# Head turns, splits and stores of the projection in another order, and attention's last three tiles' logits placed behind its outputs

## The edit

In the projection the rotated q and k are turned whole: four turns of two q heads each per block of 512 columns, and four of k, whose head is written twice side by side. The split into high and low parts is made behind the turn, from PSUM: ScalarE copies the high part, VectorE writes the low part, for q in two operations of 64 partitions that swap the halves. The turns of a block stand ahead of the step's product of the same block. The q store becomes four DMAs with runs of 512 bytes, and the pads are stored from the SyncE queue in an early step in place of ScalarE's near the end.

In attention the logits of the last three tiles are made behind the last outputs; the last two tiles' turns use the turn banks and all three tiles' logits the banks of the scores. The last norm is applied in two halves, logits start on the first half of the turned tokens, and the last tile's residual moves from VectorE to GpSimd. The diff, cut to its core (uses of changed arguments and removed helpers are left out):

```diff
...
         ada_raw = ring[0]
-        q_split = early[:, 1, :].bitcast(F32R).rearrange("p (h a n) -> p h a n", a=2, n=d.DH)
-        qt_out = early[:, 2, :].rearrange("p (h n) -> p h n", n=P)
+        qt_out = early[:, 1, :].bitcast(F32R).rearrange("p (a r n) -> p a r n", a=2, n=P)
...
-        k_split = late[:, 0:d.D].bitcast(F32R).rearrange("p (g a b n) -> p g a b n", a=2, b=2, n=d.DH)
-        kt_out = late[:, d.D:2 * d.D].rearrange("p (g a n) -> p g a n", a=2, n=P)
+        k_twice = late[:, 0:d.D // 2].rearrange("p (g b n) -> p g b n", b=2, n=d.DH)
+        kt_out = late[:, d.D:2 * d.D].bitcast(F32R).rearrange("p (g a n) -> p g a n", a=2, n=P)
...
+        def bank_of(t, n, b):
+            return ps_t[(n + b if is_latent(t) else t) % NB]
...
+            def store_pads():
+                sp.wait_ge(zeroed, 1)
...
+                if isinstance(s, int) and s == S0:
+                    store_pads()
...
-                    sp.wait_ge(moved, fills_before(t) + 2)
-                    sp.dma_start(scratch["kt"][:, :, :, bass.ds((lt + 1) * P, P)], kt_out).then_inc(k_stored, 16)
-                    sp.wait_ge(moved, fills_before(t) + 6)
-                    sp.dma_start(scratch["qt"][bass.ds(lt, 1)].rearrange("t p h n -> (t p) h n"),
-                                 qt_out).then_inc(q_stored, 16)
+                    sp.wait_ge(lo_done, block_count(t, 1))
+                    qt = scratch["qt"][bass.ds(lt, 1)].rearrange("t p (r a) n -> (t p) a r n", a=2)
+                    out_q = qt_out.bitcast(F32)
+                    for a in range(2):
+                        for side in range(2):
+                            rows = slice(side * d.DH, (side + 1) * d.DH)
+                            sp.dma_start(qt[rows, a ^ side], out_q[rows, a]).then_inc(q_stored, 16)
+                    sp.wait_ge(lo_done, block_count(t, 2))
+                    sp.dma_start(scratch["kt"][:, :, :, bass.ds((lt + 1) * P, P)], kt_out.bitcast(F32)).then_inc(k_stored, 16)
             run(sp, step, ahead=1)
...
                         heads = heads_of(n)
-                        pool.tensor_tensor(rot_a[:, heads, :], rot_a[:, heads, :], rot_b[:, heads, :],
-                                           ALU.add).then_inc(added, 1)
+                        to, left, right = rot_a[:, heads, :], rot_a[:, heads, :], rot_b[:, heads, :]
+                        if n == NBLK - 1:
+                            to, left, right = k_twice, copies(left, 2, 2), copies(right, 2, 2)
+                        pool.tensor_tensor(to, left, right, ALU.add).then_inc(added, 1)
...
-            def split_hi(t):
...
+            def split_hi(t, n, b):
+                if n not in blocks(t):
+                    return
+                bank = bank_of(t, n, b)
+                act.wait_ge(turned, block_count(t, n))
+                if n < NBLK - 1:
+                    wait(act, q_stored, 64 * (t - S0))
+                    act.activation(qt_out[:, 0, FILL * n:FILL * (n + 1), :], bank[:], ACT.Copy,
+                                   scale=d.DH ** -0.5).then_inc(hi_done, 1)
+                else:
                     if is_latent(t):
-                        wait(act, q_stored if is_q else k_stored, 16 * (t - S0))
-                    if is_q:
-                        dst, src = qt_out[:, h:h + FILL, :], bank[:]
-                    else:
-                        src = bank[:].rearrange("p (g s) n -> p g s n", s=2)
-                        dst = kt_out[:, h:h + 2] if is_latent(t) else k_ctx[:, h:h + 2, :, t * P:(t + 1) * P]
-                    act.activation(dst, src, ACT.Copy, scale=d.DH ** -0.5 if is_q else 1.0).then_inc(moved, 1)
+                        wait(act, k_stored, 16 * (t - S0))
+                    dst = kt_out[:, :, 0, :] if is_latent(t) else k_ctx[:, :, 0, t * P:(t + 1) * P]
+                    act.activation(dst, bank[:], ACT.Copy).then_inc(hi_done, 1)
...
                 if in_range(s - 2):
-                    split_hi(s - 2)
+                    split_hi(s - 2, 0, b)
...
                 if in_range(s - 2):
-                    move(s - 2, 0)
-                    move(s - 2, 1)
+                    split_hi(s - 2, 1, b)
+                    split_hi(s - 2, 2, b)
                 if in_range(s - 1):
                     split_v_hi(s - 1)
-                if in_range(s - 2):
-                    move(s - 2, 2)
...
-                if isinstance(s, int) and s == S1:
-                    store_pads()
...
-            def split_lo(t):
...
+            def split_lo(t, n, b):
+                if n not in blocks(t):
+                    return
+                bank = bank_of(t, n, b)
+                dve.wait_ge(hi_done, block_count(t, n))
+                if n < NBLK - 1:
+                    pairs = slice(FILL * n, FILL * (n + 1))
+                    for side in range(2):
+                        of, to = (slice(x * d.DH, (x + 1) * d.DH) for x in (side, 1 - side))
+                        last = dve.scalar_tensor_tensor(out=qt_out[to, 1, pairs, :], in0=bank[of], scalar=d.DH ** -0.5,
+                                                        in1=qt_out[of, 0, pairs, :].bitcast(F32),
+                                                        op0=ALU.mult, op1=ALU.subtract)
+                    last.then_inc(lo_done, 1)
+                else:
+                    hi, lo = ((kt_out[:, :, a, :] if is_latent(t) else k_ctx[:, :, a, t * P:(t + 1) * P]) for a in range(2))
+                    dve.tensor_tensor(lo, bank[:], hi.bitcast(F32), ALU.subtract).then_inc(lo_done, 1)
...
                 dve.wait_ge(projected, block_count(t, n))
-                wait(dve, hi_done, t)
-                wait(dve, lo_done, t)
+                if not isinstance(t, int) or t > S0:
+                    dve.wait_ge(turned, block_count(t - 1, n))
+                elif n == NBLK - 1:
+                    wait(dve, turned, t)
...
                 else:
-                    dve.tensor_copy(rot_a[:, heads, :], src).then_inc(rotated, 1)
+                    dve.tensor_copy(k_twice, copies(src, 2, 2)).then_inc(rotated, 1)
...
                     finish_mod(s - 2 - S0)
-                if in_range(s - 2):
-                    split_lo(s - 2)
                 for n in range(NBLK):
+                    if n != 1 and in_range(s - 2):
+                        split_lo(s - 2, n, b)
                     if in_range(t) and n in blocks(t):
                         rotate(t, n)
+                    if n == 0 and in_range(s - 2):
+                        split_lo(s - 2, 1, b)
                     if n == 1 and in_range(t) and is_latent(t):
...
-            def turn_heads(t, n):
...
+            def turn_heads(t, n, b):
+                if n not in blocks(t):
+                    return
+                pe.wait_ge(added, block_count(t, n))
+                wait(pe, lo_done, block_count(t, n) - NB)
+                bank = bank_of(t, n, b)
+                for i in range(FILL):
+                    if n < NBLK - 1:
+                        src = rot_a[:, 2 * (FILL * n + i):2 * (FILL * n + i + 1), :].rearrange("p h n -> p (h n)")
+                    else:
+                        src = k_twice[:, i].rearrange("p b n -> p (b n)")
+                    last = pe.transpose(bank[:, i, :], src, const["ident"][:])
+                last.then_inc(turned, 1)
...
                 for n in range(NBLK):
+                    if in_range(s - 2):
+                        turn_heads(s - 2, n, b)
                     if in_range(s - 1) and n in blocks(s - 1):
...
                         turn_x(s, b)
-                    if in_range(s - 2):
-                        turn_heads(s - 2, n)
                 if in_range(s - 1) and is_latent(s - 1):
...
+        def at_end(t, what):
+            return isinstance(t, int) and (t >= LAST - 1 or t == LAST - 2 and what != "X")
...
+        end_logits, end_turned = ps_s[0][0:d.E, 0:P], ps_s[1][:, 0:d.E]
...
                 if is_last(t):
+                    pool.wait_ge(t_done, NT + 1)
+                    pool.tensor_tensor(r_end, z_end, row_rg[:], ALU.mult).then_inc(scaled, 1)
+                    pool.wait_ge(scaled, 2 * t + 1)
+                    pool.tensor_tensor(r_end, r_end, row_rb[:], ALU.add).then_inc(r_done, 1)
                     return
...
+                bank = ps_t[half if at_end(t, "X") else BANK_OF[0, ("X", half)]]
+                act.activation(tt[:, 4 * half:4 * half + 4, :], bank[:], ACT.Copy).then_inc(tt_moved, 1)
...
+                wait(act, aff_done, t)
+                act.activation(lg_exp[:], src, ACT.Exp, bias=lg_max[:], accum_out=lg_sum[:]).then_inc(lg_expd, 1)
...
+                halves = (slice(0, BANK), slice(BANK, d.D)) if is_last(t) else (slice(0, d.D),)
+                for cols in halves:
+                    z_t = (z_end if is_last(t) else z)[:, cols]
+                    act.activation(z_t, z_t, ACT.Identity, scale=rstd[:], bias=shift_z[:]).then_inc(n_done, 1)
+            def finish_logits():
+                move_logits(LAST - 2, end_logits)
```

(171 more changed lines are left out.)

## What the kernel has to compute

```python
u = x * (1 + sc1) + sh1
q, k, v = split_qkv(u, w_qkv)
q = (apply_rope(q, cos, sin) * scale).reshape(bsz, n, N_KV_HEADS, GROUP, HEAD_DIM)
k = apply_rope(k, cos, sin)
...
p = jax.nn.softmax(jnp.concatenate([s_ctx, s_loc, sinks], axis=-1), axis=-1)
...
x = layer_norm(DEEPNORM_ALPHA * x + g1 * y, ln1_g[i], ln1_b[i])
t = x * (1 + sc2) + sh2
aff = jax.nn.softmax((t @ router).astype(jnp.float32), axis=-1)
gate, idx = lax.top_k(jnp.swapaxes(aff, 1, 2), cap)
```

## Where the time went without the edit

| what | value |
|---|---|
| median of three runs | 3505.19 us |
| the profiled execution | 3504.19 us |
| its span | 3502.2 us |
| TensorE busy in the span | 3338.7 us (95%) |
| granted clock, mean | 0.976 |
| a latent tile of the projection | 20.65 us |
| last ps_q product of the projection | 400.76 us |
| store of the last tile's qt issued | 416.71 us |
| first instruction of attention's queue | 421.05 us |
| last ps_y product of attention | 1190.98 us |
| store of the last affinities issued | 1210.62 us |
| next stage starts | 1212.54 us |

### Its profile

One profiled execution on the slowest core, in us unless ns is written; L12 is line 12 of the kernel. 1 busy time (PEld: TensorE's weight loads), 2 busy tenths in 40 slices (PEclk: granted clock), 3 DMA queues, 4 the chain that ended last, 5 costly groups with the idle time before them and its releaser, 6 DMA issues.

```text
span 3502.2 us, 48634 instructions
## 1 busy us (share of the span) xinstructions
PE 3338.7 (95%) x17136; PEld 2719.6 (78%) x17136; DVE 2030.1 (58%) x2366; ACT 1586.8 (45%) x2062; POOL 741.1 (21%) x651
## 2 busy tenths in 40 slices
PE   7999679999999769999999999999999999999996
PEld 4888557777777558888888888888888888888885
DVE  3655457777777555555555555555555555555766
ACT  3444266666666424434444344344344344443442
POOL 0111155555555300000000000000000000000656
PEclk9999889999999879999999999999999999999998
DMA  7455543333333345665656656656656556566773
GB/s 228 138 165 173 189 122 103 115 113 107 112 110 106 110 148 181 217 195 189 216 180 204 215 171 213 208 177 214 200 184 215 184 200 215 175 208 220 254 272 130
DMA packets 345320, 619.60 MB, mean 177 GB/s; under 512 B 18306, under 2 KB 113570, under 8 KB 343202
## 3 DMA queue, kind: packets, MB, share of 16 engines
q1 hardware_dynamic: 327876, 575.97, 48.9%
q0 software_dynamic: 10080, 36.97, 4.5%
q10 hardware_dynamic: 7296, 5.77, 0.5%
HBM read 544.59 MB, written 74.07 MB: 177 GB/s over the span
## 4 chain that ended last, share of the span: by engine, by line
PE 57%; DVE 2%; issue 2%; ACT 1%; POOL 1%; DMA 0%; POOLq 0%; ACTq 0%; DVEq 0%
PE ps_b L1958 28%; PE ps_a L1958 26%; PE ps_et L1899 2%; ACT w_hi L1326 1%; DVE w_lo L1329 1%; DVE hid L1839 1%; POOL rstd L1655 0%; PE ps_i L1889 0%; DVE stats L1786 0%; DMA xg<-tok_scr,index 0%; POOL tile L1661 0%; DMA spare<-res_scr,index_near 0%; POOL tile L1659 0%; POOL spare L1659 0%; POOL spare L1661 0%
## 5 line engine op out<-in xcount | busy, mean ns | idle before, releaser
L1329 DVE TENSOR_TENSOR w_lo<-raw,w_hi 128x2048 fp32r<-128x2048 f32 x384 | 898.8, 2341 | 955.8 <-ACT w_hi L1326 955.8
L1326 ACT ACTIVATE w_hi<-raw 128x2048 fp32r<-128x2048 f32 x384 | 735.8, 1916 | 1258.3 <-PE ps_a L1958 668.5
L1727 POOL DMA_INDIRECT res_scr<-y,index_out x30 | 68.2, 2272 | 1590.0 <-DVE y L1780 1471.8
L1958 PE MATMUL ps_b<-w_hi,xt_hi 128*128 128x512 f32 x1024 | 402.7, 393 | 0.0
L1958 PE MATMUL ps_a<-w_hi,xt_hi 128*128 128x512 f32 x1024 | 400.5, 391 | 0.0
L1958 PE MATMUL ps_b<-w_hi,xt_lo 128*128 128x512 f32 x1024 | 399.3, 390 | 0.0
L1958 PE MATMUL ps_b<-w_lo,xt_hi 128*128 128x512 f32 x1024 | 399.2, 390 | 0.0
L1958 PE MATMUL ps_a<-w_hi,xt_lo 128*128 128x512 f32 x1024 | 398.9, 390 | 0.0
L1958 PE MATMUL ps_a<-w_lo,xt_hi 128*128 128x512 f32 x1024 | 398.6, 389 | 0.0
L1052 DVE TENSOR_TENSOR pt_lo<-ps_pt,pt_hi 128x512 fp32r<-128x512 f32 x320 | 217.7, 685 | 115.1 <-ACT pt_hi L924 112.9
L917 ACT ACTIVATE prob<-ps_s,neg_max 128x641 f32<-128x641 f32 x256 | 202.9, 794 | 89.9 <-DVE neg_max L1038 88.3
(11 more groups left out here) (257 smaller groups left out, 6205.1 us busy)
## 6 DMA issues: line engine op xcount, KB each, us to landing
raw<-in_moe_w SPq DMA_DIRECT2D x192, 2048.0 KB, 8.0
k_in<-kt_scr SPq DMA_DIRECT2D x64, 384.0 KB, 4.1
first_ring<-in_ada_w SPq DMA_DIRECT2D x22, 1024.0 KB, 11.3
qt_scr<-first_ring SPq DMA_DIRECT2D x16, 1024.0 KB, 4.8
q_in<-qt_scr SPq DMA_DIRECT2D x64, 256.0 KB, 3.6
v_in<-v_scr SPq DMA_DIRECT2D x64, 192.0 KB, 3.4
kt_scr<-late SPq DMA_DIRECT2D x16, 512.0 KB, 3.6
xa_in<-in_x SPq DMA_DIRECT2D x16, 512.0 KB, 3.7
```

The lines of the kernel that those rows point to most:

```text
L1326: eng.activation(self.w_hi[b][:], src, ACT.Copy).then_inc(self.w_hi_done, 1)
L1329: eng.tensor_tensor(self.w_lo[b][:], src, self.w_hi[b][:].bitcast(F32), ALU.subtract).then_inc(self.w_lo_done, 1)
L1727: pool.indirect_dma_start(scratch["res"], bass.IndirectOffsetOnAxis(ap=index_out[s][:], axis=0), y[:, s, :], None, compute_op=ALU.add).the ...
L1958: last = pe.matmul(acc[:, s, :], x[:, k0 + k, rows], w[b][:, k, :], start=(first and k == 0 and i == 0), stop=(stop and k == KH - 1 and i ...
```

## Forecast, written ahead of the run

In the projection TensorE was taken to wait for ada_sum, at 20.95 us a tile. The sum was 3505 + 4.5 - 6 - 6 = 3497.5, some tenths less for the context tiles: 3497 us, range 3479 to 3504 us.

## Measured

About level: a run takes 0.14% less time than it did.

| what | before | after |
|---|---|---|
| median, twenty runs each | 3504.94 us | 3499.69 us |
| lowest to highest | 3503.38 to 3506.13 us | 3497.35 to 3502.24 us |
| span of the profiled execution | 3502.2 us | 3498.6 us |
| first to last ps_m | 93.17 to 401.96 us | 90.53 to 409.29 us |
| first instruction of attention's queue | 421.05 us | 424.30 us |

The ratio is 0.9986, with an interval of 0.9979 to 0.9992: 5.2 us faster. The two profiled spans differ by 3.6 us. Before the first ps_m, 2.6 us are gained; the steady part of the projection loses 10.0; its drain gains 4.1 (last ps_m to attention: 19.09 us, then 15.01); attention gains 6.4 (791.49, then 785.12); the experts' part differs by 0.5.

What follows compares the result with a forecast made beforehand.

Steps and rivals of the forecast that it cites:

- the wait for VectorE in the projection: Projection tiles: TensorE waits for ada_sum, which ends 0.8 us later behind the q low parts; 20.95 us a tile, not 19.4.
- the term of attention's end: Attention's end: with free banks and the norm in halves, the last affinities leave 6 us earlier; the last turns had waited 5.10 us.
- The tiles' loss: Projection tiles: 20.65 + 0.8 + 0.4 - 0.9 = 20.95 us, 0.3 us slower a tile, about 4.5 us in all.
- the start's gain: Projection's start: some tenths of a us less for the two context tiles.
- the drain's gain: Projection's drain: 6 us off, with the split behind the turns and the pads stored earlier; ScalarE had idled 3.77 us issuing pads.
- faster by over 0.2%: Whole kernel: outcome of a time more than 0.2% below the kernel before, chance 0.60.
- within 0.2%: Whole kernel: outcome of a time within 0.2% of the kernel before, chance 0.31.
- 1.8 was put for the high and the low parts: Between u_hi and u_lo: ScalarE's q high part takes about 0.6 us and VectorE's two q low parts 1.2 us.
- 0.4 was put: Projection step: four transposes ahead of the step's first product add 0.4 us.
- the price of the stores: Projection's drain: the q store now goes in 512-byte runs, named as a reservation to the 6 us gain, without its own size.

## Afterwards

### Why the prediction was right, and where its terms were off

The forecast was 3497 us, 8 us faster, by three terms: +4.5 us in the projection's tiles, -6 us in its drain (the time between its last products and attention's start), -6 us at attention's end. Measured were 3499.69 us, 5.2 us faster. The direction, the wait for VectorE in the projection and the term of attention's end held. The tiles' loss and the start's gain were put too small, and the drain's gain too large. That the total came within 2.7 us is in part luck: the tiles lost 5.5 us more than forecast and the drain gained 1.9 us less, while a start that was put at some tenths gained over 4 us by the change. Of the three outcomes that were given chances, the likeliest one, faster by over 0.2% (0.60), did not come: the ratio is 0.9986, and within 0.2% had 0.31.

**The main cause of the outcome: the projection's saving is eaten by a wait for VectorE.** The prediction said that TensorE would not run at its own pace once half of the head transposes were gone, because the q low parts now stand between u_hi and u_lo on VectorE, and ada_sum, which TensorE waits for at the end of every step, ends later. The trace has this wait, 1.70 to 1.87 us a tile, where there was none. With TensorE's use of the sum moved behind the next block, a tile took 19.33 us and the kernel 3468.39 us, 31.3 us less than the changed kernel. With one of the two low-part operations left out, 0.69 us each, the wait shrank by 0.7 us and the kernel took 3484.73 us; a quarter of the q low parts is then not computed. With the projection's part of the change alone the kernel took 3506.92 us, and 3505.13 us without any change. The whole gain is attention's part: alone it took 3498.48 us.

**The tile's length was mis-sized.** The forecast was 20.95 us a tile; it took 21.08 to 21.31, on average 21.20 without the falls of the clock. From the start of u_hi to the start of u_lo it took 1.10 us before and takes 3.00 us after: 1.9 us more, where 1.8 was put for the high and the low parts. The two low parts take 1.43 us to the start of u_lo, not 1.2. In every second tile u_hi itself also starts 0.5 us later, where 0.4 was put, and in the others 0.3 us later. From the second rotation to the end of ada_sum nothing changed (6.17 us before and after). The term of +4.5 us in all measured +10.0, first to last ps_m (308.8 us before, 318.8 after): of the 5.5 us more, some 3.5 us are the longer tile and 3.2 us the clock, less 1.2 us in the last interval, which is 0.9 us shorter where 0.3 us more was forecast.

**The clock's fall was not in the sum.** The prediction had no term for it. In two of fourteen tiles the granted clock fell from 1.00 to 0.50 (2.4 to 1.2 GHz) right behind the wait, which made the tile 1.6 us longer (22.69 us in place of 21.11); in the projection's part alone it fell in three. With waits of 1.00 to 1.17 us it fell in none. The Trainium skill, page "TensorE: Matmul & The Clock Gate", Part 1, says that the throttled state is the default and that activity releases the throttle; the trace agrees, as the fall comes behind idle time and the products start every 0.23 us again from 201.02 us, after 3 us of products at the low clock. A wait of 1.84 us was followed by a fall twice in this trace, and by none a tile later (284.54 us), so the wait alone doesn't decide it. What else does is open.

**The start was missed.** All that the prediction had for it was "some tenths less for the two context tiles". From the first u_lo to the first ps_m it took 44.05 us before and 39.52 us after. Before, the turn of the first context tile's keys waited 7.81 us for a split that stood behind three weight conversions on VectorE (6.68 us); now the turn comes ahead of the split and waits for none of it. TensorE's and VectorE's timelines of the kernel before, then TensorE's of the kernel after:

```profile
66.37 1.09 PE L550 MATMUL ps_t<-ident,late 128*128 128x128 f32 x4 [7.81 <-DVE late L421]
```

```profile
58.94 6.68 DVE L397 TENSOR_TENSOR wqkv_lo<-first_ring,wqkv_hi 128x2048 fp32r<-128x2048 f32 x3
65.54 0.68 DVE L421 TENSOR_TENSOR late<-rot_a,late 128x512 fp32r<-128x512 f32 x1
```

```profile
61.35 0.66 PE L552 MATMUL ps_t<-ident,late 128*128 128x128 f32 x4
```

The stretch is 4.5 us shorter. With attention's part of the change alone it took 43.91 us, and with the projection's part alone 38.11 us, so it is the projection's part that shortens it. The profiled start was 1.9 us later besides (first u_lo at 51.01 us, 49.12 before), which also differs between other traces (48.60 to 50.13 us).

**The drain gained 4.1 us, not 6.** The prediction gave the gain to two things, the pads' issues and the split behind the turns. Both are real, and together larger than 6 us: the q store is issued 5.34 us behind the last ps_m, where it was 14.75 us. With the pads back on ScalarE it was 10.28 us, so 4.9 us are the pads' and 4.5 us the split's. The step that failed is the price of the stores, which the prediction named ("though the q store now goes in 512-byte runs") and put at too little: 5.3 of these 9.4 us are lost again. The q store is issued as four DMAs that take 3.54 us to issue, where one took 0.33, and the k store, which was issued ahead of it before, leaves 3.59 us after the first of them. It is the landing of the k store that SyncE waits for last. From the first q store's issue to attention's first instruction it takes 9.7 us, and took 4.3. No run put the q store back alone, so this price is read from the trace and not tested. The Trainium skill, page "Trainium Kernel Development and Optimization", Key Constraints, says that issuing from several engines saves only the sequencer's issue time; this case agrees in the sense that issue time is what the pads cost, 5.12 us of ScalarE.

**Attention's end was right in size, by two parts that were not both foreseen.** 6 us were forecast, 6.4 us measured (6.6 us with attention's part alone). The last affinities leave 13.78 us after the last output product, where they left after 19.64 us, as foreseen. But the stage ends 3.2 us behind that store's issue instead of 1.9, as the affinities' store lands 2.7 us after its issue, where it took 1.4 us: 1.3 us are given back. The residual, now on GpSimd, ends at 1205.11 us, and its store goes out 1.07 us ahead of that of the affinities. That this is what holds it is likely but not shown: with the low-part operation left out the residual's store left 1.17 us ahead, and the affinities' landed after 1.6 us. In return attention's body is 1.8 us shorter (769.93 us to the last output product before, 768.13 after). That is attention's part too: alone it took 767.81 us, and 769.49 us with the projection's part alone. The likely reason, not tested, is that the third last tile's logits no longer stand between the outputs. The last tile's logits ran at the low clock, 3.44 us against 1.91 for those of the tile before, and did so before the change as well (3.57 us).

### What to carry to other kernels

Work taken from the engine that sets the pace is a gain only up to the next engine's slack. Before the change the sum that TensorE waits for was ready 0.93 us early; the change used 2.7 us, 1.3 us as TensorE came sooner and 1.4 us as the sum came later. Read the slack of every wait in the loop first; where one is thin, take the result a block later, which here cost no work and was worth 31 us to the changed kernel. No run did so in the kernel before, where TensorE waited for nothing in the loop. A split of a store into pieces is paid at the queue that issues it, and shows where that queue ends the stage.

### What the runs showed of the hardware that was not expected

- A wait of 1.84 us in a loop of 21.2 us was followed by a fall of the granted clock to 0.50 in two of fourteen tiles. Three traces have such waits: the changed kernel, the one with the projection's part alone, and the one with the pads late. In them 7 of the 21 waits of 1.83 to 1.88 us were followed by a fall, and none of the 21 waits of 1.68 to 1.70 us. At the low clock a 512-column product starts every 0.43 us, at the high one every 0.23 us.
- Four DMA issues of 256 KB in 512-byte runs took 3.54 us on SyncE's queue, 0.89 us each on average; one of 1 MB in long runs took 0.33 us. Each of them landed in 4.0 us by the median, the large one in 4.8 us.
